# Eleven engine blocks become five in a two-layer hybrid trunk on eight cores

### What does this kernel compute?

```python
def hybrid_layer(x, ctx, c, c_ctx, ...):
    shift, scale, gate = jnp.split(jax.nn.silu(c) @ ada_w + ada_b, 3, axis=-1)    # also for ctx with c_ctx
    h = rms_norm(x, norm_w) * (1.0 + scale[:, None, :]) + shift[:, None, :]       # also for ctx
    p = split_proj(h @ w_in)                                                      # width 3104
    a = gla_mixer(...)      # A: chunked gated linear attention, both directions, context first
    b = fourier_mix(p['b_v'], fnet_w)     # B: 2-D Fourier transform, real part, then a 256x256 product
    c_ = swa_mixer(...)     # C: banded windowed attention with sinks
    d = na_mixer(...)       # D: 2-D neighbourhood attention
    y = jnp.concatenate([a * silu(p['a_g']), b * silu(p['b_g']),
                         c_ * silu(p['c_g']), d * silu(p['d_g'])], axis=-1) @ w_out
    return x + gate[:, None, :] * y                                               # ctx too, but in the last layer

def reference(x, c, ctx, c_ctx, ...):
    for i in range(2):
        x, ctx = hybrid_layer(x, ctx, c, c_ctx, ..., need_ctx=(i < 1))
    return x
```

### What was edited?

Blocks are merged: `front` runs the projection and both attentions, `mixing` runs linear attention, the Fourier branch and the output stage, each engine taking the parts' programs one after the other. Five blocks are left. What the removed block ends ordered is now ordered by waits: on the stores of the projection, on the evictions of linear attention out of PSUM before the transform, on loads counted within the block. The wait for `Wb` moves from the ends of the modulation block and of the output block to the first projection matmul, and the wait for the stores of layer 0's output moves to the readers in layer 1. Layer 1's `Wb` rows are loaded in two halves: four after the gates of the Fourier branch have landed, four after the rows of the output weights `Wo`. Before, all eight were loaded after the transform's table had landed, ahead of `Wo`. Two tile addresses move.

```diff
     def build(self):
         self.mod_weights(0)
         for l in range(DEPTH):
-            self.proj(l)
-            self.attention(l)
-            self.gla(l)
-            self.fnet(l)
-            self.outp(l)
+            self.front(l)
+            self.mixing(l)
...
# mod_weights, pool
             self.load_weights(q, l, wb_in)
-            q.wait_ge(wb_in, 128)
...
-    def load_weights(self, q, l, sig):
-        for k in range(8):
+    def load_weights(self, q, l, sig, rows=range(8)):
+        for k in rows:
...
# proj
+        def stored(q):
+            for s in range(3 if l else 0):
+                q.wait_ge_base(S('x_store%d' % s))
...
# proj, sp: before the loads of tiles 6 and on; act: before the first evictions; pool: at its start
+                stored(q)
...
# proj, pe, before the first matmul of a tile
                     q.wait_ge(hTd, 2 * (i + 1))
+                    q.wait_ge_base(S('w_in'))
...
# proj, pool
-            for b in range(2):
+            stores_done(q)
+
+        def stores_done(q, parities=(0, 1)):
+            for b in parities:
                 q.wait_ge(st0[b], before(len(groups) + (len(groups) + b) % 2, tok_stores))
                 q.wait_ge(st1[b], before(len(groups) + (len(groups) + b) % 2, T_stores))
+        def pe_done(q):
+            q.wait_ge(hTd, 2 * n)
+            q.wait_ge(evA, chunk[-1][1])
+            q.wait_ge(evD, chunk[-1][2])
+            q.wait_ge(lr, n)
+            q.wait_ge(ctd, 2 * hr[n])
...
-    def attention(self, l):
-        c, a = self.attn_c(l), self.gla_tiles(l)
+    def front(self, l):
+        p, c, a = self.proj(l), self.attn_c(l), self.gla_tiles(l)
         d = self.attn_d(l, a)
         def sp(q):
+            p['sp'](q)
+            p['stores_done'](q)
             c['sp'](q)
             d['sp'](q)
...
         def pe(q):
+            p['pe'](q)
+            p['pe_done'](q)
             c['pe'](q)
             c['done'](q)
             d['pe'](q)
         def act(q):
+            p['act'](q)
             c['act'](q)
             d['act'](q)
         def dve(q):
+            p['dve'](q)
+            p['stores_done'](q, (1,))
             c['dve'](q)
             d['dve'](q)
         def pool(q):
+            p['pool'](q)
             self.gla_weights(q, a)
...
# gla
+        def sp_done(q):
+            if ahead:
+                q.wait_ge(S('mod_raw'), 1)
+        def pe_done(q):
+            q.wait_ge(adds, nl[n])
+            q.wait_ge(kept, nk[n])
+            q.wait_ge(sts, nst[n])
+            q.wait_ge(t4, ntr[n])
+            q.wait_ge(pms, no[n])
+            q.wait_ge(exs, nd[n])
+            q.wait_ge(gs, 2 * nd[n])
+            if ahead:
+                q.wait_ge(mrd, 6)
+                q.wait_ge(S('mod_raw'), 1)
...
+    def mixing(self, l):
+        a = self.gla(l)
+        b = self.fnet(l)
+        o = self.outp(l)
+        def sp(q):
+            a['sp'](q)
+            a['sp_done'](q)
+            b['sp'](q)
+            o['sp'](q)
+        def pe(q):
+            a['pe'](q)
+            a['pe_done'](q)
+            b['pe'](q)
+            o['pe'](q)
...
# fnet, pool
             if need_ctx:
-                q.wait_ge(m3_in, 64)
-                self.load_weights(q, l + 1, S('w_in'))
+                for j in range(3):
+                    q.wait_ge(g_in[j], 16 * third.count(j))
+                self.load_weights(q, l + 1, S('w_in'), range(4))
             q.wait_ge(mm, nb3)
             for k in range(2, 8):
                 q.e.dma_start(out=O['Wo'][:, k, :], in_=L['wo'][k * 128:(k + 1) * 128, :]).then_inc(*O['wo_in'].up(16))
+            if need_ctx:
+                self.load_weights(q, l + 1, S('w_in'), range(4, 8))
...
# outp, pool
-            for s in range(3):
+            for s in range(3 if last else 0):
                 q.wait_ge(xst[s], 16 * ((n + 2 - s) // 3))
-            if not last:
-                q.wait_all(S('w_in'))
```

More of the change, by code:

```diff
@@ L35 @@
 C_AT = 145920
+DEN_AT = 139776
 FX_AT = [137216, C_AT - 32768]
@@ L683, in pool @@
                                   in_=sDT[b][:, :, 0:n4 * 128]).then_inc(*st1[b].up(16))
-            for b in range(2):
+            stores_done(q)
+        def stores_done(q, parities=(0, 1)):
+            for b in parities:
                 q.wait_ge(st0[b], before(len(groups) + (len(groups) + b) % 2, tok_stores))
                 q.wait_ge(st1[b], before(len(groups) + (len(groups) + b) % 2, T_stores))
-        self.run(sp=sp, act=act, pe=pe, dve=dve, pool=pool)
+        def pe_done(q):
[4 more added lines that the diff above has]
+            q.wait_ge(ctd, 2 * hr[n])
+        return dict(sp=sp, act=act, pe=pe, dve=dve, pool=pool, stores_done=stores_done, pe_done=pe_done)
     def c_tiles(self, l):
@@ L694, in c_tiles @@
         NK, NQ = (NTILE, NTILE) if need_ctx else (HALO, OWN)
-        c, lo = Carve(self.nc, "_c%d" % l, C_AT if need_ctx else WB_AT), Carve(self.nc, "_cl%d" % l, C_AT - 4096 if need_ctx else C_AT)
+        c, lo = Carve(self.nc, "_c%d" % l, C_AT if need_ctx else WB_AT), Carve(self.nc, "_cl%d" % l, DEN_AT if need_ctx else C_AT)
         C = dict(l=l, NK=NK, NQ=NQ, q_first=0 if need_ctx else 2)
@@ L776, in arrived @@
         def arrived(q, sigs, j):
-            q.wait_ge_base(sigs[j]) if j < early else q.wait_ge(sigs[j], 32)
+            q.wait_ge(sigs[j], 32)
         def sp(q):
@@ L791, in pe @@
         def pe(q):
-            q.wait_ge_base(m_in)
+            q.wait_ge(m_in, 32)
             for t in range(n + 1):
@@ L874, in attn_d @@
         q_first = 0 if need_ctx else 2
-        c = Carve(self.nc, "_d%d" % l, self.top, C_AT - 4096 if need_ctx else C_AT)
+        c = Carve(self.nc, "_d%d" % l, self.top, DEN_AT if need_ctx else C_AT)
         QT, KT = c("dQT", [128, 2, NK * 128], BF16), c("dKT", [128, 2, NK * 128], BF16)
@@ L1115, in gla @@
         T4, kdt = c("aT4", [128, q1 - q0, 512], BF16), c("akd", [128, NTILE, 256], BF16)
-        Ga = c("aG", [128, q1 - q0, 256], BF16)
         dl = c("adl", [128, NTILE, 2], F32)
@@ L1129, in gla @@
             aw, mrow = c.ring("aada", [128, 512], F32, 8), c.ring("amrow", [2, 512], F32, 2)
+        Ga = c("aG", [128, q1 - q0, 256], BF16)
         AT = self.psall[:, 0:2048].rearrange("p (h c) -> p h c", h=4)[:, :, 0:128]
@@ L1443, in dve, with act, pool @@
                     m.then_inc(*ys.up())
+        def sp_done(q):
[12 more added lines that the diff above has]
+                q.wait_ge(S('mod_raw'), 1)
+        return dict(sp=sp, act=act, pe=pe, dve=dve, pool=pool, sp_done=sp_done, pe_done=pe_done)
+    def mixing(self, l):
[12 more added lines that the diff above has]
+            o['pe'](q)
+        def act(q):
+            a['act'](q)
+            b['act'](q)
+            o['act'](q)
+        def dve(q):
+            a['dve'](q)
+            b['dve'](q)
+            o['dve'](q)
+        def pool(q):
+            a['pool'](q)
+            b['pool'](q)
+            o['pool'](q)
         self.run(sp=sp, act=act, pe=pe, dve=dve, pool=pool)
@@ L1577, in bank @@
                 return PS[g % 8]
-            q.wait_ge_base(d1_in)
-            q.wait_ge_base(x0_in)
+            q.wait_ge(d1_in, 16)
+            q.wait_ge(x0_in, 32)
             for g in range(nb1):
@@ L1596, in pe @@
             q.wait_ge(eD, 16)
-            q.wait_ge(m3_in, 64) if need_ctx else q.wait_ge_base(m3_in)
+            q.wait_ge(m3_in, 64 if need_ctx else 16)
             for kk in range(64 // k2):
@@ L1628, in pe @@
                 m.then_inc(*mm.up())
-        self.run(sp=sp, act=act, pool=pool, dve=dve, pe=pe)
+        return dict(sp=sp, act=act, pool=pool, dve=dve, pe=pe)
     def o_tiles(self, l):
@@ L1691, in arrived @@
         def arrived(q, sigs, i):
-            q.wait_ge(sigs[i % 4], 16 * (i // 4)) if i >= 4 else q.wait_ge_base(sigs[i])
+            q.wait_ge(sigs[i % 4], 16 * (i // 4 + 1))
         def sp(q):
@@ L1739, in pe @@
                     q.wait_ge(gb, 2 * nmod)
-                    q.wait_ge_base(O['wo_in'])
+                    q.wait_ge(O['wo_in'], 96)
                     q.wait_ge(wod, 2)
@@ L1752, in dve @@
                 q.e.tensor_copy(out=gcol[:, :, i, :], in_=bc(modT[:, 16:24, i:i + 1], [128, 8, 128])).then_inc(*gc.up())
-            q.wait_ge_base(O['ws_in'])
-            q.wait_ge_base(O['onb_in'])
+            q.wait_ge(O['ws_in'], 32)
+            q.wait_ge(O['onb_in'], 16)
             for k in range(2):
@@ L1758, in dve @@
             if not last:
-                q.wait_ge_base(O['small'])
+                q.wait_ge(O['small'], 32)
+                q.wait_ge(S('mod_raw'), 1)
                 nxt, An = self.modT[l + 1], self.Amod[l + 1]
@@ L1789, in pool @@
                 q.e.dma_start(out=dst, in_=xo[i % 3]).then_inc(*xst[i % 3].up(16))
-            for s in range(3):
+            for s in range(3 if last else 0):
                 q.wait_ge(xst[s], 16 * ((n + 2 - s) // 3))
-            if not last:
-                q.wait_all(S('w_in'))
-        self.run(sp=sp, act=act, pe=pe, dve=dve, pool=pool)
```

(1 more changed line is left out.)

### What does the profiler show before the change?

How to read it: one execution, slowest core, us unless ns; L and a number is a source line. 1 busy time by engine, 2 the same in 40 slices (tenths; PEclk the granted TensorE clock), 3 DMA queues, 4 the chain that set the end, 5 groups by cost and what they waited for, 6 DMA issues and landing times. The chain is left out here.

```text
span 1932.0 us, 42556 instructions; the slowest of 8 cores (1894.7 to 1932.0 us)
## 1 busy us (share of the span) xinstructions
PE 1579.2 (82%) x13430; PEld 894.1 (46%) x13430; DVE 1087.4 (56%) x2946; ACT 1163.8 (60%) x2422; POOL 493.1 (26%) x703
## 2 busy tenths in 40 slices
PE   7189999989938898799766999599996768684778
PEld 1045455444524465563265554355453535462654
DVE  0014555444554568797974566145557725688745
ACT  0167777666629998893681322567675669794711
POOL 0014455445550010003110011135457811000011
PEclk9689999999969899659757999799998988855589
DMA  9823333345358430305579799312443376220177
GB/s 281 159 82 90 92 112 107 82 102 125 105 132 253 131 117 19 100 3 159 139 176 197 234 322 321 105 57 58 115 145 124 114 236 182 62 68 14 39 205 264
DMA packets 142786, 262.15 MB, mean 136 GB/s; under 512 B 25860, under 2 KB 96632, under 8 KB 140200
## 3 DMA queue, kind: packets, MB, share of 16 engines
q1 hardware_dynamic: 114136, 159.76, 28.8%
q0 software_dynamic: 28432, 99.67, 19.3%
HBM read 194.21 MB, written 81.04 MB: 142 GB/s over the span
## 5 line engine op out<-in xcount | busy, mean ns | idle before, releaser
L534 PE MATMUL psb<-Wb,hT_p 128*128 128x512 bf16 (+2 forms) x2752 | 603.8, 379 | 17.9 <-ACT sA_p L470 17.8
L534 PEld LDWEIGHTS psb<-Wb,hT_p 128*128 128x128 bf16 x2752 | 272.0, 99 | 325.9 <-issue 42.5
L974 ACT ACTIVATE dPT_d<-psb 128x1024 bf16<-128x1024 f32 (+1 forms) x196 | 159.8, 900 | 21.1 <-PE psb L941 20.8
L455 ACT ACTIVATE hT_p<-psb,modT,Amod 128x128 bf16<-128x128 f32 x432 | 153.7, 444 | 0.0
L1746 PE MATMUL psb<-Wo_o,yT_oa 128*128 128x512 bf16 x544 | 124.5, 383 | 3.9 <-DVE Wo_o L1757 3.9
L574 DVE COPY raw_p<-psb 128x384 f32<-128x384 f32 x54 | 30.1, 557 | 157.9 <-PE psb L534 157.9
L582 DVE CAST sDV_p<-psb 128x256 bf16<-128x256 f32 x54 | 22.9, 424 | 164.3 <-PE psb L534 164.3
L518 PE MATMUL psb<-ident_f_sb,xn_p 128*128 128x128 f32 x432 | 60.8, 286 | 49.5 <-ACT xn_p L444 42.2
L1716 ACT ACTIVATE yT_oa<-psb 128x1024 bf16<-128x1024 bf16 x34 | 34.7, 1023 | 97.3 <-PE psb L1733 97.3
L475 ACT ACTIVATE raw_p<-psb 128x512 f32<-128x512 f32 x54 | 32.2, 596 | 96.1 <-PE psb L534 96.1
L658 POOL TENSOR_TENSOR cqk_p<-nrm_p,wc_p 128x384 f32<-128x384 f32 x34 | 38.3, 1125 | 184.8 <-DVE nrm_p L601 184.7
(11 more groups left out here) (209 smaller groups left out, 3503.8 us busy)
## 6 DMA issues: line engine op xcount, KB each, us to landing
xt_p<-xin SPq DMA_DIRECT2D x34, 512.0 KB, 3.8
oxt_o<-xin SPq DMA_DIRECT2D x34, 512.0 KB, 6.0
X<-xo_o POOLq DMA_DIRECT2D x34, 512.0 KB, 7.0
xt<-X SPq DMA_DIRECT2D x34, 512.0 KB, 4.6
Wb<-wp POOLq DMA_DIRECT2D x16, 776.0 KB, 29.0
adaw_m<-ada_w SPq DMA_DIRECT2D x8, 1536.0 KB, 13.2
Gs<-sG_p POOLq DMA_DIRECT2D x12, 1024.0 KB, 6.7
aada_a<-ada_w POOLq DMA_DIRECT2D x48, 256.0 KB, 4.1
```

The costliest lines, as they stand in the source:

```text
L455: a = q.e.activation(out=hT[i % 3][:, kc, :], in_=TP[hf][:, kk * 128:(kk + 1) * 128], func=AF.Identity, scale=Am[:, kc, mi:mi + 1], bias=m ...
L534: m = q.e.matmul(MM[g % 4][:, 0:c1 - c0], lhsT=hT[i % 3][:, kc, :], rhs=Wb[:, kc, c0:c1], start=(kc == 0), stop=(kc == 7))
L974: q.e.activation(out=PT[s % 6].rearrange("p (e c) -> p e c", e=2)[:, :, 0:w], in_=ST[s % 3].rearrange("p (e c) -> p e c", e=2)[:, :, 0:w], ...
```

### How fast was the old version?

| | |
|---|---|
| time before, median of 3 | 1931.0 us (1925.22 to 1936.41) |
| the profiled execution's own time | 1933.54 us |
| span of its slowest core | 1932.0 us (all cores 1894.7 to 1932.0) |
| busy: TensorE, ScalarE, VectorE, GpSimd | 1579.2, 1163.8, 1087.4, 493.1 us |
| DMA over the span | 262.15 MB, mean 136 GB/s |

### What was expected?

The prediction took TensorE's idle time at block edges, mostly waits for blocks to close, as the time to win: 13 + 7 + 8 + 8 + 3 + 5 + 8 = 52 us, so 1931 becomes 1879 us, between 1860 and 1904.

### Faster or slower?

| | before | after |
|---|---|---|
| median, 14 runs each | 1932.54 us | 1920.61 us |
| the profiled execution's own time | 1933.54 us | 1921.72 us |
| span of its slowest core | 1932.0 us | 1920.2 us |

A forecast was written before the change was run, and what follows sets the result against it.

The forecast's parts named there:

- The projection weights are waited for later, so 13 us of the start go: Start, before layer 0's projection: token loads, norms and transposes run under the weight loads; 13 of 36.8 us idle go.
- Layer 1's projection no longer waits for the last store of layer 0's output, 8 us: Before layer 1's projection: without the wait for the last store, 8 of 17.0 us of TensorE's idle time go.
- In layer 0's Fourier branch the gates are loaded first, and half of layer 1's eight weight rows move into the output stage: 8 us: Layer 0's transform: TensorE's 11.8 us wait for gates queued behind weights shrinks; 8 us of gain counted.
- The caution that DMA work is only moved: Layer 0's weight rows: half moves into an output stage already at DMA share 0.99, so only 8 us counted, not 20.
- Layer 0's attention, 7 us: Before layer 0's first attention: it needs only early parts, so 7 of 9.3 us of TensorE's idle time go.
- The Fourier transform of each layer, 4 us twice: Before each transform: evictions wait for VectorE's and ScalarE's tails, so only 4 of 12.2 us go, twice.
- Layer 1's attention, 3 us: At layer 1's attention: merging the blocks gives 3 us.
- The last output stage, 5 us: Before the last output stage: 5 of 10.6 us of TensorE's idle time go.

### Why was the prediction wrong in size and right in direction?

The forecast was 1879 us, 52 less than before; the kernel took 1920.6, 12 to 13 less (ratio 0.9931, 0.9904 to 0.9959). The main cause: two of the waits that the change deletes were also enforced by the end of the block, which the change keeps. A block here does not end until the transfers that GpSimd issued have landed, whether or not an instruction waits for them. With those two block ends told not to wait for GpSimd's transfers, and all else as changed, the time fell to 0.9832 of before (0.9776 to 0.9888), about 19 us less. At these two ends GpSimd's program had finished with an instruction DRAIN, 47.1 and 10.4 us long on the slowest core; it was then gone. All stretches below are means of the eight cores where no other core is named; each point starts with a term of the forecast in a few words.

- *The projection weights are waited for later, so 13 us of the start go.* Nothing went: 37.6 us of idle TensorE before, 38.7 after. On the slowest core the last weight row landed at 85.2 us and the next block opened at 85.8. The step that failed is taking the deleted wait for the only one. It would have been too large anyway: with the block end open the next block began at 63.4 us, but the token tiles, sharing the DMA with the weights, took a median of 21.7 us to land instead of 7.0, and the idle time only fell to 32.7 us (36.5 and 37.7 in two runs on the same chip with this block end as it was). That the shared DMA makes the tokens late is read from the trace; no run isolates it. The Trainium skill, "DMA: Bandwidth & Descriptors", section "Issuing engines are not separate DMA queues", says that transfers started by different engines run on the same DMA engines and interleave; the trace agrees, with 21.7 for 7.0 us.

- *Layer 1's projection no longer waits for the last store of layer 0's output, 8 us.* The gap was 16.3 us before and 15.8 after: the same failure, since GpSimd issues those stores. With the block end open it was 4.1 us. A block end with none of GpSimd's transfers under way cost TensorE 3.1 us, so the 11.7 us are not the meeting of the engines. Nor are they the landing alone: on the slowest core the last store landed at 1209.4 us, and the DRAIN ended 4.0 us later, at 1213.4. At the start it ended 0.4 us after the landing; the reason for the difference stays open.

- *In layer 0's Fourier branch the gates are loaded first, and half of layer 1's eight weight rows move into the output stage: 8 us.* The step that failed is where the second half goes. It is issued right behind the output weights, so it shares the DMA with the output stage's first loads, and the wait for gates (11.8 us on the slowest core) became one for the output norm's scale, issued behind the stage's first tiles and landing 37.4 us later (a wait of 21.4 us). From linear attention to the first output matmul it took 100.1 us before and 101.3 after; with the old order of the loads in the merged blocks 101.5, and the whole kernel's ratio was the same 0.9931. The caution that DMA work is only moved was right, and should have brought the term to zero. With the second half issued row by row inside the output stage the first output matmul came 15.9 us sooner, the output matmuls took 24.5 us longer, and the kernel took 0.9959 of before (0.9926 to 0.9991).

- *Layer 0's attention, 7 us.* Right: 9.4 to 1.4 us. Afterwards TensorE waits only for the last eviction, and for no load.

- *The Fourier transform of each layer, 4 us twice.* Nearly right: its first product starts 11.0 us sooner and takes 8 longer, since its evictions still queue behind linear attention's tail on ScalarE and VectorE (product from 966.4 us, evictions from 975.9 and 976.9 on the slowest core); some 3 us remain in each layer. In layer 0 they are used up by the wait ahead of the output matmul.

- *Layer 1's attention, 3 us.* Right in size, 2.5 us, though the forecast showed no row for it: the gap gives 6.5 us, and attention C takes 4.0 longer. TensorE now arrives while the keys and gates are still landing; on the slowest core it waits 7.0 us for keys ahead of attention C, which is what is left of the gap, and 3.4 for gates inside it.

- *The last output stage, 5 us.* The gap of 10.6 us on the slowest core went to 1.3, but 8.4 us came up behind it, for the same scale as in layer 0. Of the 5.6 us between linear attention and the first output matmul the transform gives 3; 3 are left of the 5.

- Not in the forecast: each output stage got 1.7 to 2.0 us longer. TensorE now stands idle right ahead of it, and the first 16 matmuls of layer 0 took 6.45 us, the next 3.62. In the run with the old order of the loads, where TensorE had waited 1.2 us, they took 3.61, at a granted clock of 1.00. In the changed kernel the granted clock was 0.55 of full speed (2.4 GHz) over the 6.45 us and 1.00 over the next 3.6, so these first matmuls ran nearly at the lower level of 1.2 GHz after the 21.4 us of idle time.

The sum from the trace: 8.0 at layer 0's attention, 2.5 at layer 1's, 5.6 ahead of the last output stage and 0.5 at layer 1's projection, less 1.1 at the start, 1.2 ahead of layer 0's output stage and 3.7 in the two output stages, is 10.6 us. The stretches left out, modulation and layer 0's projection and linear attention above all, took about 4 us longer in the same profiled execution, so the mean span of the cores fell 6.4 us (1912.2 to 1905.9) and that of the slowest core 11.8; the 13 us of the ratio come from many executions of each kernel and not from these two. Of the 41 us by which 10.6 falls short of 52, the two waits that the block ends kept account for 21.6, the gates for 12, and the longer output stages for 3.7.

### What carries over to other kernels?

Before counting a deleted wait as time, look for what else holds the same moment. Here it was a row in the profile: GpSimd's DRAIN at the end of a block, 34.9 us long in the Fourier block of the kernel before. Compare also with a block end at which no such transfer is under way. A gap that is filled from a full DMA moves to the next buffer; count it as zero until some transfer is shown to leave the stretch. And a gap's worth is what remains at the next point where engines meet, not the idle time that vanished.

### What did the runs show of the hardware that was not expected?

- The end of a block waited for the transfers that GpSimd had issued, with no wait in any program: a DRAIN of GpSimd took 47.1 us, and the next block opened at 85.8 us with the last landing at 85.2; told not to wait for them, at 63.4. With none under way the same DRAIN took 3.0 us.
- Weight rows of 776 KB took 15.3 to 45.9 us to land when eight were issued together, and a load of 512 KB from another queue beside them 21.7 us instead of 7.0.
- One such row in a stage that runs at a DMA share near 1 cost a stall of about 5 us each time (18.8 us in four waits of TensorE).
